# A dense two-byte copy of each second-layer weight piece for the third kind of product, in the experts' loop of a one-core kernel

**Profiler page.** How to read it: one execution, slowest core, us unless ns; L and a number is a source line. 1 busy time by engine, 2 the same in 40 slices (tenths; PEclk the granted TensorE clock), 3 DMA queues, 4 the chain that set the end, 5 groups by cost and what they waited for, 6 DMA issues and landing times.

```text
span 3116.5 us, 60031 instructions
## 1 busy us (share of the span) xinstructions
PE 3003.6 (96%) x23778; PEld 2470.9 (79%) x23778; DVE 2147.2 (69%) x3051; ACT 1508.4 (48%) x2037; POOL 38.5 (1%) x37
## 2 busy tenths in 40 slices
PE   8898999999997899999899899999999999999998
PEld 7877999999997789989899787777777777777654
DVE  7976444555657855756599997777777777777655
ACT  6643344666634533644444585444444444444444
POOL 1000000000000200000000000000000000000000
PEclk9899999999998999999999999999999999999999
DMA  6255565444363333436555426565565656556654
GB/s 226 69 204 191 168 186 175 151 147 149 123 237 122 129 102 110 163 114 194 191 174 180 143 83 201 188 198 192 188 199 192 199 190 195 191 192 202 202 194 148
DMA packets 143960, 529.89 MB, mean 170 GB/s; under 512 B 16992, under 2 KB 17760, under 8 KB 142048
## 3 DMA queue, kind: packets, MB, share of 16 engines
q1 hardware_dynamic: 141120, 515.57, 50.7%
q10 hardware_dynamic: 2592, 10.68, 1.0%
HBM read 521.99 MB, written 4.19 MB: 169 GB/s over the span
## 4 chain that ended last, share of the span: by engine, by line
PE 39%; DVE 10%; issue 1%; DMA 1%; ACT 0%; DVEq 0%; SPq 0%; ACTq 0%
PE ps L2636 22%; PE ps L2567 17%; DVE mem L236 3%; DVE mem L2915 2%; DVE mem L2918 1%; PE ps L263 1%; DVE mem L2420 1%; DVE mem L2421 1%; DVE mem L2423 0%; DVE mem L2905 0%; DVE mem L2422 0%; DMA mem<-sub_keys 0%; DVE mem L2419 0%; DVE mem L2875 0%; DVE mem L2878 0%
## 5 line engine op out<-in xcount | busy, mean ns | idle before, releaser
L236 DVE TENSOR_TENSOR mem<-mem,rounded 128x1024 bf16<-128x1024 f32 x952 | 1155.9, 1227 | 693.2 <-ACT rounded L230 684.2
L230 ACT CAST rounded<-mem 128x1024 fp32r<-128x1024 f32 x952 | 992.3, 1047 | 1298.2 <-DMA mem<-experts 320.8
L263 PE MATMUL ps<-rounded 128*128 128x256 f32 x3328 | 470.0, 290 | 15.3 <-DVE mem L236 13.4
L263 PE MATMUL ps<-rounded,mem 128*128 128x256 bf16 x3328 | 439.1, 277 | 0.9 <-DVE mem L2373 0.5
L263 PEld LDWEIGHTS ps<-rounded 128*128 128x128 f32 x3328 | 418.6, 191 | 20.0 <-issue 14.1
L263 PE MATMUL ps<-mem,rounded 128*128 128x256 bf16 x3328 | 423.2, 274 | 9.2 <-DVE mem L236 9.2
L263 PEld LDWEIGHTS ps<-rounded,mem 128*128 128x128 bf16 x3328 | 312.9, 97 | 60.9 <-issue 1.9
L263 PEld LDWEIGHTS ps<-mem,rounded 128*128 128x128 bf16 x3328 | 316.4, 98 | 53.8 <-DVE mem L236 7.7
L2636 PE MATMUL ps<-rounded 128*128 128x512 f32 x1024 | 335.2, 441 | 2.1 <-DVE mem L2962 2.1
L2944 DVE TENSOR_TENSOR mem<-mem,ps 128x512 f32<-128x512 f32 x392 | 268.5, 685 | 59.9 <-PE ps L2636 52.8
L2636 PE MATMUL ps<-mem,rounded 128*128 128x512 bf16 x1024 | 306.9, 381 | 0.0
(11 more groups left out here) (430 smaller groups left out, 2474.0 us busy)
## 6 DMA issues: line engine op xcount, KB each, us to landing
mem<-experts SPq DMA_DIRECT2D x512, 512.0 KB, 3.9
mem<-weights SPq DMA_DIRECT2D x440, 512.0 KB, 3.6
mem<-x_t SPq DMA_DIRECT2D x4, 512.0 KB, 10.1
mem<-x_rows SPq DMA_DIRECT2D x1, 2048.0 KB, 10.0
mem<-cmp_w_k ACTq DMA_DIRECT2D x4, 512.0 KB, 5.5
mem<-cmp_w_v ACTq DMA_DIRECT2D x4, 512.0 KB, 4.8
h_rows<-mem SPq DMA_DIRECT2D x1, 2048.0 KB, 7.3
mem<-h_rows ACTq DMA_DIRECT2D x1, 2048.0 KB, 7.8
```

What stands on the lines that cost most here:

```text
L230: self.nc.scalar.copy(self.parts(c % SLOTS)[0], self.raw(c % RAW)).then_inc(self.high_done, 1)
L236: self.nc.vector.tensor_tensor(wl, self.raw(c % RAW), wh.bitcast(F32), ALU.subtract).then_inc(self.low_done, 1)
L263: mm = self.nc.tensor.matmul(self.ps[:, bank, half * 256:half * 256 + 256], a, b, start=(part == 0 and n == 0), stop=(part == PIECES - 1 a ...
```

**Starting point.**

| what | before |
|---|---|
| median of 3 runs | 3120.86 us (3118.21 to 3121.59) |
| profiled execution's span | 3116.5 us |
| PE busy | 3003.6 us (96%) |
| PE weight loads busy (overlap PE) | 2470.9 us (79%) |
| DVE busy | 2147.2 us (69%) |
| ACT busy | 1508.4 us (48%) |
| HBM over the span | 169 GB/s |

**Reference program.**

```python
hid = jax.nn.gelu(jnp.einsum('pd,phkd->phk', xb, u_tab[eb]))
return jnp.einsum('phk,phkd->pd', (gb * hid), v_tab[eb])
```

**Patch.** ACT writes, beside the high part, a plain two-byte copy of each piece of a down tile into one of four buffers (one for each part). The copies lie in memory of gate slots that are read by then. Kind 2 of the down tile reads this copy instead of every second element of the high part. The second round of six steps is unrolled, so that the copies begin with the third round: 36 steps of the loop, and the tiles 49 to 63 of the last part. `top` waits until the same part of the tile before has been multiplied.

```diff
+    v_tops = [k.at(WG + 2048 + PIECE // 2 * part, PIECE // 2).bitcast(BF16) for part in range(PIECES)]
-    BODY = 6
+    BODY, UNROLLED = 6, 2
...
-        with eng.Fori(1, rounds) as m:
+        for m in range(1, UNROLLED):
+            for j in range(BODY):
+                step(j, m, True)
+        with eng.Fori(UNROLLED, rounds) as m:
             for j in range(BODY):
                 step(j, m, True)
...
+    def dense(j, m):
+        return j > WITH_UP or j < WITH_UP and (not isinstance(m, int) or m >= UNROLLED)
...
                             a, b = token_products(...)[i]
+                            if i == 2 and dense(j, m):
+                                b = v_tops[part][:, half * BANK:(half + 1) * BANK]
...
+            def top(j, part, m):
+                c = v_piece(j, part)
+                act.wait_ge(g_low, BODY * (UNROLLED - 1) + 2)
+                act.wait_ge(k.landed[c % RAW], (m * (PER // RAW) + (c // RAW + 1)) * 16)
+                act.wait_ge(k.multiplied, m * PER + (v_piece(j - 1, part) + 1))
+                nc.scalar.copy(v_tops[part], k.raw(c % RAW))
...
                 nc.scalar.copy(gparts[j % 2][0], w[...]).then_inc(g_high, 1)
                 if j < WITH_UP:
                     for part in range(PIECES):
+                        if dense(j, m):
+                            top(j, part, m)
                         k.high(act, v_piece(j, part), m, PER)
                 if j < PAIRS - 1:
                     for part in range(PIECES):
+                        if j >= WITH_UP:
+                            top(j + 1, part, m)
                         k.high(act, v_piece(j, PIECES) + part, m, PER)
```

**After the run.** Run time went up by 2.9%.

The changed kernel takes 3211.5 us (median, 3208.2 to 3212.9) against 3120.9 us: a ratio of 1.0289, 95% interval 1.0278 to 1.0300, so 91 us slower. The profiled executions differ by the same: spans of 3207.8 and 3116.5 us.

The account below looks back on a forecast made before the run. PE was taken to bound the experts' steps. From 3120.9 us, about 7 us gained by denser operands and 60 us added by fifteen PE pauses of 4.0 us gave 3174 us, range 3163 to 3190; chance of slower 0.93.

Parts of the forecast that it names:

- The gain of the dense operand: Down tiles, kind 2: a dense moving operand takes 378 ns a product against 387 strided, about 7 us over 51 tiles.
- ACT's added work is hidden: In the loop: a copy of about 0.96 us per piece is hidden, as a tile pair gives ACT 21.7 us.
- The pauses: Before tiles 49 to 63: PE waits for copy, high part, low part, gates' low part and signals, 4.0 us each, 60 us.
- 3120.9 - 7 + 60: Whole kernel: time before, less the dense operand's gain, plus fifteen PE pauses, 3174 us; a lower clock only might lengthen it.
- Later transfers: Behind the delayed splits: transfers coming later could make the kernel longer than forecast; no size of its own given.
- The other way out: Last part: ACT's order does not hold the gates' low part back, only the 7 us remain, 3114 us; chance of faster 0.05.

**Why the prediction was wrong in size, and right in direction and mechanism.**

Forecast was 3174 us, 3163 to 3190; measured were 3211.5 us. The main cause of the outcome is a wait: in the last 15 tiles ACT's copy into one of only four buffers waits until PE has multiplied the same part of the tile before, so PE stands still 4.0 us before each tile and multiplies at half clock behind it. With two sets of four buffers in that part, and every copy kept, the kernel took 3113.5 us.

- **The gain of the dense operand.** Forecast: about 7 us over 51 tiles, 8 to 9 ns for each product. Measured: 379 in place of 387 ns for a product and 21.52 in place of 21.66 us for a pair of tiles; 3117.4 us with the copies in the loop alone and 3113.5 us with all copies and no pauses, 3.9 and 7.8 us below the kernel before. Right; the whole times, which spread by 5 to 6 us over the runs of one kernel, bear out its size less sharply than the products do. The Trainium skill, "SBUF — State Buffer", section "Door 1: The DMA port swizzle", says that two-byte elements can be read with a stride of up to 8 for free. By this rule the change would have gained nothing; the products' 387 and 379 ns at a stride of 2 and of 1 contradict it for PE's moving operand, and the measurement decides.
- **ACT's added work is hidden.** Right for the loop, and for the last part too: there ACT was busy 119 of 150 us without loss once the wait was moved back.
- **The pauses.** Forecast: 0.96 + 1.08 + 1.14 + 0.68 + 0.1 = 4.0 us, 15 times. Measured: 4.02 us, 15 times, 60.2 us. Right. With the wait kept and no copy made in that part the pause is 3.1 us, less by the copy, and the kernel still takes 3209.7 us: the wait is the cause, not the work.
- **The step that failed: the sum "3120.9 - 7 + 60" gave the granted clock nothing.** It stood only as a possibility that would "make it longer", and the range's upper end left it 16 us. Measured: the clock, 1.00 in this part before, was 0.84 on the mean, with stretches of some 3 to 5 us at 1.2 GHz in or behind a pause, 2.3 us lost for each tile, about 37 us in all. With the pauses filled by 18 more products each, the clock stayed at 1.00 and the kernel took 3176.6 us, close to the forecast's 3174 us. The trace of the kernel before had no tile of the last part at the lower clock, but it had the risk and the price elsewhere: behind one wait of PE of 2.65 us the clock was 0.58 over 3.4 us, and eight products of 256 columns took 1.93 us in place of 1.08. How often it would happen could not be read there, since behind the 2.07 us wait before tile 48 the clock stayed at 1.00. The rows, from the timeline and the windows before:

```profile
1748.84 1.08 PE L2567 MATMUL ps<-rounded,mem 128*128 128x256 bf16 x8
...
1756.83 1.69 PE L2567 MATMUL ps<-rounded 128*128 128x256 f32 x8 [2.65 <-ACT mem L2754]
1758.32 1.93 PE L2567 MATMUL ps<-rounded,mem 128*128 128x256 bf16 x8
...
1756.80:1760.20 3.40, 3.37 (x17) 2.72 (x18) 3.29 (x8) 2.36 (x5) 0.00 (x0) 0.58 0.81 277
```

- **Later transfers.** They were named as a second thing that could make it longer. No wait of PE in the last part ended on a transfer.
- **The other way out.** "Not slower, 3114 us" was named for the case that ACT's order does not hold the gates back. It did hold them back; with the wait taken away by a second set of buffers the time was just that, 3113.5 us.

**What to carry to other kernels.**

A buffer's reuse distance has to be counted in the order of each stage: four buffers were eight pieces deep where two kinds of tile alternate and four pieces deep where they don't, while the pipeline around them ran six ahead. A wait put into an in-order engine also holds up what stands behind it there, here the next tile's gates. When a change makes PE stop regularly, add the clock to the pause: here 2.3 us for each pause of 4.0 us, and 3.1 us for each of 3.1 us.

**What the runs showed of the hardware that was not expected.**

The clock's loss was not larger behind the longer pause: behind pauses of 3.1 us PE lost 3.1 us for each tile, behind pauses of 4.0 us it lost 2.3 us. Nor is it the same in every execution: the kernel with the wait alone took 3196.4 us once and 3208.1 to 3211.4 us three times, and one and the same wait of 2.07 us before tile 48 was followed by a low clock in the profiled executions of the changed kernel (0.56 over 3.5 us) and of the kernel with two sets of buffers (0.51 over 3.5 us), and by 1.00 in the kernel before and in the one with the copies in the loop alone. Why was not settled.

Products that the kernel does not need are enough to hold the clock: with 18 of them in each pause it read 1.00, and the kernel did 270 products more in 35 us less. A moving two-byte operand at a stride of two costs 8 ns for 512 columns (387 in place of 379 ns).
